# First norm, routing arithmetic and last-stage loads moved across three stage borders

**Profiler page.** One profiled execution on the slowest core, in us unless ns is written; L12 is line 12 of the kernel. 1 busy time (PEld: TensorE's weight loads), 2 busy tenths in 40 slices (PEclk: granted clock), 3 DMA queues, 4 the chain that ended last, 5 costly groups with the idle time before them and its releaser, 6 DMA issues. The chain is left out here.

```text
span 1572.9 us, 26564 instructions
## 1 busy us (share of the span) xinstructions
PE 1322.5 (84%) x7035; PEld 1043.9 (66%) x7036; DVE 963.1 (61%) x2027; ACT 560.0 (36%) x1019; POOL 633.5 (40%) x515
## 2 busy tenths in 40 slices
PE   3555999999976647999999762999999999999485
PEld 2444788888853425888888641787888887888231
DVE  7957655566539945455556454685554685675198
ACT  1115222332231224222222112685544685675132
POOL 2721332222207841344444333475434275465340
PEclk7777999999988977999999875999999999999797
DMA  9896112111245246444445742899776699895696
GB/s 235 284 320 201 54 57 72 58 53 53 101 124 74 83 132 241 165 174 182 165 160 179 210 139 87 301 370 376 271 267 240 217 376 387 296 382 195 259 415 254
DMA packets 178988, 322.83 MB, mean 205 GB/s; under 512 B 21925, under 2 KB 107221, under 8 KB 178670
## 3 DMA queue, kind: packets, MB, share of 16 engines
q1 hardware_dynamic: 154658, 271.59, 50.7%
q0 software_dynamic: 13664, 45.70, 7.8%
q10 hardware_dynamic: 10612, 4.87, 1.4%
HBM read 235.73 MB, written 86.39 MB: 205 GB/s over the span
## 5 line engine op out<-in xcount | busy, mean ns | idle before, releaser
L2160 POOL TENSOR_TENSOR down_lo<-expert_raw,down_hi (+1 forms) x64 | 155.4, 2449 | 182.4 <-ACT down_hi L2250 182.4
L2296 DVE TENSOR_TENSOR up_lo<-expert_raw,up_hi (+1 forms) x128 | 166.0, 1356 | 20.2 <-ACT up_hi L2245 20.0
L697 PE MATMUL ps_up<-up_hi,xT_hi 128*128 x400 | 161.6, 404 | 2.9 <-DVE up_lo L2296 2.9
L699 PE MATMUL ps_up<-up_hi,xT_lo 128*128 x400 | 157.5, 394 | 0.0
L698 PE MATMUL ps_up<-up_lo,xT_hi 128*128 x400 | 157.0, 393 | 0.0
L2245 ACT ACTIVATE up_hi<-expert_raw (+1 forms) x128 | 125.8, 1063 | 3.4 <-DMA expert_raw<-in_w 1.8
L697 PE MATMUL ps_out<-wout_hi,catT_hi 128*128 128x512 f32 (+1 forms) x272 | 110.8, 407 | 1.7 <-DVE catT_lo L1740 1.6
L698 PE MATMUL ps_out<-wout_lo,catT_hi 128*128 128x512 f32 (+1 forms) x272 | 108.9, 400 | 0.0
L699 PE MATMUL ps_out<-wout_hi,catT_lo 128*128 128x512 f32 (+1 forms) x272 | 108.7, 400 | 0.0
L852 POOL TENSOR_TENSOR v<-v,lng 128x512 f32<-128x512 f32 (+1 forms) x17 | 21.9, 1288 | 195.2 <-DVE v L1001 195.2
L2290 DVE TENSOR_TENSOR xT_lo<-ps_xT,xT_hi 128x512 fp32r<-128x512 f32 x102 | 65.7, 685 | 52.6 <-ACT xT_hi L2238 52.4
(11 more groups left out here) (394 smaller groups left out, 3267.2 us busy)
## 6 DMA issues: line engine op xcount, KB each, us to landing
expert_raw<-in_w SPq DMA_DIRECT2D x96, 1024.0 KB, 9.6
expert_rows<-yo SPq DMA_DIRECT2D x49, 512.0 KB, 8.2
wada<-in_w_ada SPq DMA_DIRECT2D x12, 2048.0 KB, 9.2
x<-in_x_prompt SPq DMA_DIRECT2D x32, 512.0 KB, 4.2
expert_rows<-blank SPq DMA_DIRECT2D x31, 512.0 KB, 4.1
x_rows<-x SPq DMA_DIRECT2D x16, 512.0 KB, 2.7
moe_in_rows<-h SPq DMA_DIRECT2D x16, 512.0 KB, 2.9
x<-x_rows SPq DMA_DIRECT2D x16, 512.0 KB, 11.9
```

Source lines behind the costliest of these rows:

```text
L697: pe.matmul(out, left(0, k), right(0, k), start=k == 0, stop=False)
L699: last = pe.matmul(out, left(1, k), right(0, k), start=False, stop=k == n - 1)
L2160: pool.tensor_tensor(down_piece(down_lo, run, m), raw_piece(run, 2, m, 1), down_piece(down_hi, run, m).bitcast(F32), ALU.subtract).then_in ...
L2296: dve.tensor_tensor(up_piece(up_lo, run, m), raw_piece(run, m // 2, m % 2, KD // 2), up_piece(up_hi, run, m).bitcast(F32), ALU.subtract).t ...
```

**Timings so far.**

- time, median of 3 runs (lowest to highest): 1579.38 us (1576.66 to 1590.64)
- the profiled execution's own time: 1574.58 us
- its span in the trace: 1572.9 us
- PE busy: 1322.5 us (84%)
- DVE busy: 963.1 us (61%)
- ACT busy: 560.0 us (36%)
- POOL busy: 633.5 us (40%)
- mean granted clock of TensorE: 0.916

**Reference program.**

```python
ada = silu(c) @ w_ada + b_ada                    # six rows of 1024 per sequence: sh1, sc1, gt1, sh2, sc2, gt2
h = modulate(x, g_norm1, sh1, sc1)               # rms norm, gain, shift
proj = h @ w_in                                  # 1024 -> 3 * 512: u, v, s_in
a_out = gelu(u) * chunk_spatial_mix(head_layer_norm(gelu(v)))
b_out = s5_mixer(s_in)                           # a diagonal state space model with rotations
x = x + gt1 * (concat(a_out, b_out) @ w_out)
h = modulate(x, g_norm2, sh2, sc2)
# hier_moe: best of 4 groups, then the best 2 of its 8 experts; 32 experts of 1024 -> 256 -> 1024
gate = g_w * softmax(e_top)
yb = (silu(xb @ w1[e]) * (xb @ w3[e])) @ w2[e]   # blocks of 128 rows sorted by expert
x = x + gt2 * sum_k(gate_k * yb[dest_k])
y = rms_norm(x, g_final)
```

**Change tried.** Three parts. In setup, the square, scale and shift of the first tile are appended to the work of ScalarE, VectorE and GpSimd; the stores of the rotations go from ScalarE's queue to the end of SyncE's, and the store of the first modulation rows moves behind the loop of weight loads. In route, the lookup of destinations and the gates are taken out and run by VectorE at the start of experts. Ahead of the final stage, GpSimd issues the loads of the gate row, the final gain and the first six tiles of rows as four DMAs at the end of its work in experts; their tiles, and the sample gate's, lie over the raw expert weights instead of in final's own memory.

```diff
+        flat = S.raw[:, :, :, :].rearrange("p a b n -> p (a b n)")
+        S.x3 = flat[:, 0:6 * D].rearrange("p (b n) -> p b n", b=6)
+        S.gate2, S.gate2_s, S.gf = flat[:, 6 * D:7 * D], flat[0:NS, 7 * D:8 * D], flat[:, 8 * D:9 * D]
...
+def square_x(act, S, i, n, b, r):
+    act.wait_ge(S.x_in[b], 16 * n + 16)
+
+    act.wait_ge(S.xn_ok, i)
+    act.activation(S.squares[0:r, :], S.x[0:r, b, :], ACT.Square, accum_out=S.ssq1[0:r, b:b + 1]).then_inc(S.ssq_ok, 1)
+
+
+def scale_x(dve, S, c, i, b, r):
+    dve.wait_ge(S.ssq_ok, i + 1)
+    inv_sqrt(dve, c, S.rstd1[0:r, 0:1], S.ssq1[0:r, b:b + 1], 1.0 / D, S.newton1[0:r, 0, 0:1], S.newton1[0:r, 1, 0:1])
+    dve.scalar_tensor_tensor(out=S.x[0:r, b, :], in0=S.x[0:r, b, :], scalar=S.rstd1[0:r, 0:1],
+                             in1=S.gain[0:r, :], op0=ALU.mult, op1=ALU.mult).then_inc(S.xn_ok, 1)
+
+
+def shift_x(pool, S, i, b, r):
+    pool.wait_ge(S.xn_ok, i + 1)
+    pool.tensor_tensor(S.x[0:r, b, :], S.x[0:r, b, :], S.shift[0:r, :], ALU.add).then_inc(S.h_ok, 1)
...
-                    if n == 9:
-                        sp.wait_ge(rows_ok, 8)
-                        for j in range(CT):
-                            sp.dma_start(by_quad(S.ada_d)[:, 0:4, j, :], rows[quad(j), 0:4, :]).then_inc(rows_out, 16)
+                sp.wait_ge(rows_ok, 8)
+                for j in range(CT):
+                    sp.dma_start(by_quad(S.ada_d)[:, 0:4, j, :], rows[quad(j), 0:4, :]).then_inc(rows_out, 16)
...
+                sp.wait_ge(rot_ok, 1)
+                sp.dma_start(S.rot_d[:, :, :, 0:NCH // 2], rot[:, :, :, 0:NCH // 2]).then_inc(rot_out, 16)
+                sp.wait_ge(rot_ok, 2)
+                sp.dma_start(S.rot_d[:, :, :, NCH // 2:NCH], rot[:, :, :, NCH // 2:NCH]).then_inc(rot_out, 16)
                 sp.wait_ge(ws_blk, 16 * NSEQ)
                 sp.wait_ge(k_out, 32)
                 sp.wait_ge(rows_out2, 16 * CT)
...
+                pool.wait_ge(S.mod_in, 32)
+                shift_x(pool, S, 0, 0, P)
...
-                act.wait_ge(rot_ok, 1)
-                act.dma_start(S.rot_d[:, :, :, 0:NCH // 2], rot[:, :, :, 0:NCH // 2]).then_inc(rot_out, 16)
-                act.wait_ge(rot_ok, 2)
-                act.dma_start(S.rot_d[:, :, :, NCH // 2:NCH], rot[:, :, :, NCH // 2:NCH]).then_inc(rot_out, 16)
+                square_x(act, S, 0, 0, 0, P)
...
+                dve.wait_ge(S.mod_in, 32)
+                scale_x(dve, S, Steps(dve, S.chain1), 0, 0, P)
...
-                pool.wait_ge(mod_in, 32)
-                shift_h(0, 0, 0)
                 shift_h(1, 0, 1)
                 pool.wait_ge(ln_in, 32)
...
-                square(0, 0, 0)
                 for n in range(3 * RAW):
...
-                dve.wait_ge(mod_in, 32)
-                scale_x(0, 0, 0)
...
-                many = [P, N2, NE]
-                eid = S.eid[:, :, :].rearrange("p i k -> p (i k)")
-                tt(hot[:, :, :], fan(eid, many), S.e32[:, :].unsqueeze(1).to_broadcast(many), ALU.is_equal)
-                tt(hot[:, :, :], hot[:, :, :], q32[:, :].unsqueeze(1).to_broadcast(many), ALU.mult)
-
                 dve.wait_ge(slots_in, 16)
                 dve.tensor_copy(slots_f[:, :], slots[:, :]).then_inc(slots_ok, 1)
-                c.link(dve.tensor_reduce(look[:, :], hot[:, :, :], AX.X, ALU.add))
                 dve.wait_ge(slots_mm, 1)
-                c.did(dve.tensor_copy(S.slot_tok[:, :], pt[:, 0:COLS]))
-                c.did(dve.scalar_tensor_tensor(out=S.dest[:, :, :].rearrange("p i k -> p (i k)"), in0=look[:, :],
-                                               scalar=-float(P), in1=S.slotf[:, :, :].rearrange("p i k -> p (i k)"),
-                                               op0=ALU.mult, op1=ALU.add))
-                dve.wait_ge(exp_ok, 2)
-                c.link(dve.tensor_reduce(gsum[:, :], ex4[:, :, :], AX.X, ALU.add))
-                ts(gw[:, :], ex[:, :], 1.0, ALU.add)
-                tt(gsum[:, :], gsum[:, :], gw[:, :], ALU.mult)
-                c.link(dve.reciprocal(gw[:, :], gsum[:, :]))
-                c.did(dve.tensor_copy(S.gates[:, :, 0], gw[:, :]))
-                c.link(dve.tensor_tensor(S.gates[:, :, 1], gw[:, :], ex[:, :], ALU.mult))
+                dve.tensor_copy(S.slot_tok[:, :], pt[:, 0:COLS])
+
+
+def destinations(dve, S, c):
+
+
+    def tt(out, x, y, op):
+        c.link(dve.tensor_tensor(out, x, y, op))
+
+    hot, look, ex4, ex, gsum, gw = S.hot, S.look, S.ex4, S.ex, S.gsum, S.gw
+    many = [P, 2 * NT, NE]
+    eid = S.eid[:, :, :].rearrange("p i k -> p (i k)")
+    tt(hot[:, :, :], fan(eid, many), S.e32[:, :].unsqueeze(1).to_broadcast(many), ALU.is_equal)
+    tt(hot[:, :, :], hot[:, :, :], S.q32[:, :].unsqueeze(1).to_broadcast(many), ALU.mult)
+    c.link(dve.tensor_reduce(look[:, :], hot[:, :, :], AX.X, ALU.add))
+    c.did(dve.scalar_tensor_tensor(out=S.dest[:, :, :].rearrange("p i k -> p (i k)"), in0=look[:, :],
+                                   scalar=-float(P), in1=S.slotf[:, :, :].rearrange("p i k -> p (i k)"),
+                                   op0=ALU.mult, op1=ALU.add))
+    dve.wait_ge(S.exp_ok, 2)
+    c.link(dve.tensor_reduce(gsum[:, :], ex4[:, :, :], AX.X, ALU.add))
+    c.link(dve.tensor_scalar(gw[:, :], ex[:, :], 1.0, None, ALU.add))
+    tt(gsum[:, :], gsum[:, :], gw[:, :], ALU.mult)
+    c.link(dve.reciprocal(gw[:, :], gsum[:, :]))
+    c.did(dve.tensor_copy(S.gates[:, :, 0], gw[:, :]))
+    c.link(dve.tensor_tensor(S.gates[:, :, 1], gw[:, :], ex[:, :], ALU.mult))
...
                 n = blocks(pool, step)
+                pool.wait_ge(up_l, 4 * NE)
+                pool.wait_ge(down_l, KH * NE)
+                pool.dma_start(S.gate2, S.ada_d[0:1, 5 * D:6 * D].to_broadcast([P, D])).then_inc(S.mod3_in, 16)
+                pool.dma_start(S.x3[:, 0:3, :], S.x2_d[0:3 * P, :].rearrange("(b p) n -> p b n", p=P)).then_inc(S.x3_in[0], 16)
+                pool.dma_start(S.gf, a.g_final.to_broadcast([P, D])).then_inc(S.mod3_in, 16)
+                pool.dma_start(S.x3[:, 3:6, :], S.x2_d[3 * P:6 * P, :].rearrange("(b p) n -> p b n", p=P)).then_inc(S.x3_in[1], 16)
                 for q in range(AHEAD):
...
+                destinations(dve, S, Steps(dve, S.chain6))
                 evac_x(0, 0)
...
-                sp.dma_start(gate[:, :], S.ada_d[0:1, 5 * D:6 * D].to_broadcast([P, D])).then_inc(mod_in, 16)
-                load(0, 0)
-                sp.dma_start(gf[:, :], a.g_final.to_broadcast([P, D])).then_inc(mod_in, 16)
-                for i in range(1, NB):
-                    load(i, i)
                 for q in range(NSEQ):
...
-                    dve.wait_ge(x_in[b], 16 * (i // NB) + 16)
+                    if i < NB:
+                        dve.wait_ge(S.x3_in[i // 3], 16)
+                    else:
+                        dve.wait_ge(x_in[b], 16 * (i // NB))
```

More of the change, by code:

```diff
@@ L222, in build @@
         S.block_next = sb(ctx, "block_next", [1, COLS], I32)
+        flat = S.raw[:, :, :, :].rearrange("p a b n -> p (a b n)")
+        S.x3 = flat[:, 0:6 * D].rearrange("p (b n) -> p b n", b=6)
+        S.gate2, S.gate2_s, S.gf = flat[:, 6 * D:7 * D], flat[0:NS, 7 * D:8 * D], flat[:, 8 * D:9 * D]
+        S.hot, S.look, S.q32 = sb(ctx, "r_hot", [P, 2 * NT, NE]), sb(ctx, "looked_up", [P, 2 * NT]), sb(ctx, "r_q32", [P, NE])
+        S.ex4, S.ex = sb(ctx, "exp_groups", [P, NT, EG]), sb(ctx, "exp_second", [P, NT])
+        S.gsum, S.gw = sb(ctx, "group_sum", [P, NT]), sb(ctx, "gate_whole", [P, NT])
+        S.exp_ok, S.chain6 = sem("exp_ready"), sem("dve_chain6")
+        S.mod3_in, S.x3_in = sem("mod3_loaded"), [sem("x2_first0"), sem("x2_first1")]
         route(nc, S, a)
@@ L256, in first_rows @@
     S.lnb = sb(stack, "lnb", [P, DA])
+    S.ssq1 = sb(stack, "ssq1", [P, 2])
+    S.rstd1 = sb(stack, "rstd1", [P, 2])
+    S.newton1 = sb(stack, "newton1", [P, 2, HEADS])
+    S.squares = S.psum(stack, "ps_squares", [P, 2 * 512])
+    S.ssq_ok, S.chain1, S.xn_ok, S.h_ok = sem("ssq1_ready"), sem("dve_chain1"), sem("x_scaled"), sem("h_ready")
     S.ln_in, S.mod_in, S.rot_out = sem("ln_loaded"), sem("mod1_loaded"), sem("rot_stored")
     S.win_in, S.x_in = [sem(f"win_loaded{i}") for i in range(WIN_RAW)], [sem("x_loaded0"), sem("x_loaded1")]
+def square_x(act, S, i, n, b, r):
[10 more added lines that the diff above has]
+    pool.tensor_tensor(S.x[0:r, b, :], S.x[0:r, b, :], S.shift[0:r, :], ALU.add).then_inc(S.h_ok, 1)
 def load_win(sp, S, a, n):
@@ L754, in mixin @@
         junk2 = sb(st, "junk2", [P, DA])
-        ssq = sb(st, "ssq1", [P, 2])
-        rstd = sb(st, "rstd1", [P, 2])
         v = sb(st, "v", [P, DA])
@@ L762, in mixin @@
         var = sb(st, "var", [P, HEADS])
-        newton = sb(st, "newton1", [P, 2, HEADS])
+        newton = S.newton1
         pT = S.psum(st, "ps_hT", [P, 2, 512])
@@ L768, in mixin @@
         pM = S.psum(st, "ps_mix", [P, 512])
-        junk = S.psum(st, "ps_squares", [P, 2 * 512])
         ident = S.ident
@@ L774, in mixin @@
         x_in, rows0_in = S.x_in, sem("first_chunks_loaded")
```

(32 more changed lines are left out.)

**Forecast.** Borders between stages, where TensorE stands still and a chain of small steps sets the end, were taken as the bound. Gains of 3.5 + 2.8 + 4 = 10.3 us take 1579.4 to 1569 us, 1561 to 1577 in 8 of 10 cases.

**After the run.** Change in run time: -0.42%.

| | before | after |
|---|---|---|
| time, median of 20 runs each | 1579.05 us | 1571.27 us |
| lowest, highest | 1576.01, 1591.85 us | 1568.49, 1586.12 us |
| span of the profiled execution | 1572.9 us | 1569.0 us |
| ratio of the times, 95% interval | | 0.9958 [0.9937, 0.9978] |

The kernel is faster by 7.8 us at the medians, 6.6 us by the ratio (0.42% of 1579 us, between 3.5 and 9.9 us). Compared like with like, the other 16 runs have means of 1578.4 and 1570.9 us, 7.5 us apart, and the 4 long ones 1590.9 and 1583.7 us, 7.1 apart.

What follows compares the result with a forecast made beforehand.

Steps and rivals of the forecast that it cites:

- 3.5 us at the border of setup and mixin: Setup to mixin: with the norm in setup, mixin's weight splits no longer queue behind it or share the shift's time; 3.5 us less.
- 2.8 at that of route and experts: Route to experts: without lookups, reduction and gates on VectorE, first index copy at about 963 instead of 965.77; 2.8 us less.
- 4 at that of experts and final: Experts to final: idle GpSimd issues 4 MB early, landed by 1467; first gathered rows take about 7.5 us, not 11.5; 4 less.
- the moved 5.4 us would hide in VectorE's wait: Start of experts: the work moved from route, about 5.4 us, fits in VectorE's wait of 8.67 us before its first low part.
- Its first half: Setup: ScalarE's queue free at about 113.0, norm chain of about 7.7 us ends near 120.6, block ends about 1 us later.
- four DMAs of an idle engine are free: End of experts: GpSimd, idle for 18.86 us, issues 4 MB from about 1449, which should have landed by 1467.
- The strongest way to slower: Setup barrier held 5 us longer by modulation rows behind rotations; GpSimd's 4 MB cost 3 us; about 1585 us; slower chance 0.04.

**Why the prediction was right, and which steps were not.**

The forecast was 1569 us out of 1579.4, from 3.5 us at the border of setup and mixin, 2.8 at that of route and experts, and 4 at that of experts and final. The kernel took 1571.27 us, inside the range of 1561 to 1577. The direction was right, and each border did bring something, but no term had the right size: two of the three were too large, by 2.9 and 3.0 us, and one too small, by 1.7. That the sum came close is in part luck.

**The main cause of the gain is the route border.** With the destinations and gates taken out of route, the first index copy comes 7.7 us behind the first count product instead of 12.2. With that part alone it was 7.6 us, and the time 1575.05 us against 1579.09. In the lower group of run times, which leaves out the runs with a setup 12 us longer, that is 1571.6 against 1576.0 us. The forecast had 2.8 us here, out of 5.2 us of work that it took out (two lookups of 1.29 us, a reduction of 1.28 and gates of 1.3), and did not say what holds the rest. Little did. From the issue of the slots' load to their cast it took 2.8 us instead of 5.0, since the cast no longer stood behind the two lookups and VectorE waited only 0.39 us for the slots. From the cast to `slot_tok` it took 0.8 us instead of 1.5, without the reduction, and from there to the first index copy 0.5 instead of 2.0, without the gates. That the moved 5.4 us would hide in VectorE's wait at the start of experts held: the stretch from the first index copy to the first up product is 14.2 to 14.5 us in all eight traces.

**Setup to mixin: the step that failed is "about 3.5 us less".** The forecast moved the first tile's norm out of mixin and let the gain reach the end. Its first half held: the first projection started 3.3 us earlier (129.05 against 132.35), and the block ended about 2 us later, not 1, since SyncE's queue took 15.28 us to issue the second half of the rotations. What failed is the silent step that mixin goes on from the first projection. It goes on from its weight pieces: in all eight traces the first tile's mixing product starts 11.6 to 11.7 us behind the twelfth piece, and that came at 149.08 us against 147.78. The pieces share the DMA engines with the rotations, at a busy share of 0.9 and more from 112 to 136 us; the later ones are also issued only when VectorE has freed a buffer, so the late fifth piece is handed on to the last.

The small gain that is left came from the clock. In the three traces with the first tile's norm in mixin TensorE stood still for 3.5 us ahead of that mixing product, and its granted clock in the next 4 us was 0.60 to 0.70; in the kernel after it stood still for 1.83 us and the clock was 1.00. The second tile's mixing product came 18.2 us behind the first's instead of 19.7 to 19.9. From setup's last modulation product to the second tile's mixing product it took 73.1 us after, 72.9 with only the parts in setup and mixin changed, and 73.6 with the whole change but the last stage's loads in SyncE's queue, against 74.0, 73.6 and 73.7 in the three traces without that part: a gain of 0.6 us at the means.

One line of this part the forecast put at nothing, and it cost most of what was missing: the store of the first modulation rows, moved behind the loop of weight loads, left SyncE's queue empty for 6.3 us in the middle of this transfer. With that store alone back in the loop the twelfth piece came 2.9 us earlier and the stretch was 70.7 us, 3.1 less than the 73.8 of the traces without the part and near the forecast's 3.5. This is one trace, and the run times do not confirm it. With the rotations put back in ScalarE's queue, behind the square, the stretch was 75.5 us: VectorE waited 8.47 us for them to land, which makes 0.8 of the 2.4 us more, and the other 1.6 us go with a granted clock of 0.66 for 4 us behind the first tile's mixing product.

The Trainium skill, "DMA: Bandwidth & Descriptors", section "Issuing engines are not separate DMA queues", says that DMAs of all issuing engines run on the same 16 DMA engines and interleave. The traces agree: the second half of the rotations landed at 130.6 us from ScalarE's queue and at 131.1 from SyncE's, though it was issued 7.6 us earlier there.

**Experts to final: the step that failed is that four DMAs of an idle engine are free.** The gain at the gathers was there, and larger than forecast: the first rows took 6.8 us from issue to product instead of 11.5. But the barrier at the end of experts waits for GpSimd's drain, which lasted 16.8 us with the loads and 4.5 without them, and ended 2.4 us after the last load had landed (1452.46 + 14.6 = 1467.1, against 1469.5). The first gather was issued 14.7 us behind TensorE's last product instead of 8.9. So 5.8 us went back of what the gathers and the stage behind them saved, and the first product of the last stage started 21.4 us behind the last output copy of experts, where it was 20.3 before. With the loads issued by SyncE instead, the drain was short again (4.5 us), but the loads ran beside the gathers, and the end was no nearer. The net is about 1 us: from the last output copy to the end 113.2, 112.8 and 112.9 us in three of the four traces with GpSimd's loads, 114.1 in the fourth, against 113.8 to 114.9 in the four without.

The profile of a DMA issued by GpSimd hides this. The Trainium skill, "Perfetto Trace Analysis", section "DMA Instruction — SWDGE (GPSIMD)", says that its end in the profile is when the descriptors are written, not when the data has moved; the trace agrees: the last load is shown with 0.77 us and landed after 14.6.

**The sum of what was shown** is 4.5 + 0.6 + 1.0, about 6 us. It lies within the interval of 3.5 to 9.9 us of the ratio, whose middle is 6.6, but like with like the runs are 7.5 us apart (the last section tells of the two groups), so that some 1.4 us have no place in this account. The expert blocks themselves, from the first up product to the last output copy, scatter between 476.4 and 479.1 us with no part of the change to order it.

**The strongest way to slower**, which the forecast gave 4 in 100, took place in part: the barriers of setup and of experts both opened later, by about 2 and 3 us on the trace's clock, but each behind work that had been taken off. In setup SyncE was late because it was still issuing the rotations, until 121.40, and not because it waited for the modulation rows to land.

**What to carry to other kernels.**

Work moved ahead of a barrier is free only if no engine's end of the block waits for it: look in the barrier's rows for who comes last, and for how long GpSimd's drain runs, before giving that engine DMAs to issue. At a border, follow the chain past its first product to the second tile: here the stage started 3.3 us earlier, but its first tile was done 1.3 us later, as its last weight piece came 1.3 us later. And a store or a wait that is moved within a queue of DMAs is a change of its own, to be priced by the time in which that queue then stands empty.

**What the runs showed of the hardware.**

**The clock of TensorE in setup falls out one of two ways.** In the profiled execution of the kernel before the granted clock was 0.95 from 90 to 105 us; in that of the kernel with the destinations moved alone, whose setup is the same, it was 0.50 from 90 to 112 us, with the two windows' rows here (length; busy us and count of PE, PEld, DVE, ACT, POOL; granted clock, DMA share, GB/s):

```profile
90.00:105.00 15.00, 15.00 (x247) 13.04 (x248) 12.34 (x6) 5.24 (x10) 5.38 (x4) 0.95 0.99 364
```

```profile
90.00:112.00 22.00, 22.00 (x144) 15.14 (x140) 12.56 (x6) 4.47 (x9) 6.92 (x3) 0.50 0.88 330
```

The small products there took 417 ns instead of 269 (median), and setup's last modulation product started at 117.4 us instead of 105.3. The run times of every kernel here fall into two groups, 12.4 us apart before and 12.8 after (by their means; 8 to 14 us in the smaller sets of runs). Of the eight profiled executions the six in the lower groups have this product at 105.2 to 106.0 us and the two in the upper at 117.4 and 118.2. Nothing on record orders which it will be: 4 of 20 runs before and 4 of 20 after were long. With 5 of 11 or 6 of 12 runs in the long group, a median says little of a part worth 4 us; the groups have to be compared each with its like, and stretches of the trace have to carry the reading. So with TensorE busy all the time and the same instructions to run, it was granted 1.2 GHz for 22 us in one execution and nearly 2.4 GHz for 15 us in another.

**The same chance stands behind the small difference of the two profiled executions.** In the state space stage the granted clock from 452 to 476 us was 0.79 in the trace before, 0.64 in that of the kernel with GpSimd's loads alone and 0.57 in that of the kernel after, again with the same code in that place. From the second tile's mixing product to route's first count product it took 774.3, 777.4 and 778.2 us, and 776.3 to 777.5 in the other five traces. So the trace before is some 3 us shorter than it would mostly be.

**GpSimd's drain at the end of a block lasts until the DMAs that it issued have landed, and 2.4 us more.** With 4 MB under way it took 16.8 and 15.6 us and ended at 1469.5 and 1474.6 us, 2.4 us behind the last landing (1467.1 and 1472.2); it took 4.5 us without them, both before and with the same loads moved to SyncE's queue.

**A DMA can hold the queue that issues it for 15 us.** The second half of the rotations, 2 MB, took 5.5 to 5.7 us to issue in ScalarE's queue (four traces) and 13.5 to 15.6 us in SyncE's, behind the weights and rows of the first tiles (the other four); the barrier of setup waited for it. That what stands ahead in the queue makes the difference is likely, but no run tells it from the engine or from the load of the DMA engines at that moment.
